# Modulation products sent in turn to two pairs of output rows, added by the products that turn them

**Profiler page.** The page is one execution under the profiler, slowest core; times in us unless marked ns, Lnnn a source line. Parts: engine busy times, 40 slices in busy tenths (PEclk is TensorE's granted clock), DMA queues, the critical chain, the costliest instruction groups (busy, mean ns, idle before and its releaser), DMA issues.

```text
span 1598.9 us, 32139 instructions
## 1 busy us (share of the span) xinstructions
PE 1533.3 (96%) x14083; PEld 1349.5 (84%) x14083; DVE 797.0 (50%) x1492; ACT 335.7 (21%) x712; POOL 273.4 (17%) x145
## 2 busy tenths in 40 slices
PE   7999999799799899999999999999999999999998
PEld 2667768688698688998888999998999888899997
DVE  2342334655652426667431866522766753186643
ACT  1102133534432301034400121000104430012000
POOL 3404001000000035762200000004466320000000
PEclk9999999899899899999999999999999999999999
DMA  9221330000011534434234444553443323444551
GB/s 361 101 89 69 129 109 3 2 3 19 2 43 68 134 106 158 158 109 152 110 109 155 159 158 167 183 154 106 158 159 125 140 106 122 141 158 163 181 183 41
DMA packets 110907, 191.68 MB, mean 120 GB/s; under 512 B 20888, under 2 KB 27296, under 8 KB 110640
## 3 DMA queue, kind: packets, MB, share of 16 engines
q1 hardware_dynamic: 109776, 188.29, 34.4%
q0 software_dynamic: 960, 1.33, 0.3%
q10 hardware_dynamic: 32, 0.01, 0.0%
HBM read 188.57 MB, written 1.05 MB: 119 GB/s over the span
## 4 chain that ended last, share of the span: by engine, by line
PE 86%; issue 3%; PEld 3%; DVE 3%; DMA 2%; ACT 1%; POOLq 1%; DVEq 1%; ACTq 0%; SPq 0%; PEldq 0%
PE psum L1382 22%; PE psum L1241 15%; PE psum L1216 13%; PE psum L938 6%; PE psum L863 4%; PE psum L1492 3%; PE psum L1237 3%; PEld psum L1511 2%; PE psum L1427 2%; PE psum L1099 2%; PE psum L1511 2%; PE psum L1531 1%; PE psum L1306 1%; PE psum L1350 1%; DMA arena<-in_x 1%
## 5 line engine op out<-in xcount | busy, mean ns | idle before, releaser
L1382 PEld LDWEIGHTS psum<-arena 128*128 128x128 f32 x3136 | 350.5, 192 | 0.1
L1382 PE MATMUL psum<-arena 128*128 128x128 f32 x3136 | 350.5, 274 | 0.0
L1241 PE MATMUL psum<-arena 128*128 128x128 f32 x2240 | 263.8, 277 | 5.3 <-POOLq L846 5.3
L1241 PEld LDWEIGHTS psum<-arena 128*128 128x128 f32 x2240 | 256.9, 193 | 13.8 <-issue 13.6
L1952 ACT ACTIVATE arena<-psum 128x512 f32<-128x512 f32 (+6 forms) x238 | 115.9, 493 | 650.6 <-PE psum L1382 176.7
L1216 PE MATMUL psum<-arena 128*128 128x256 f32 x928 | 202.6, 379 | 0.0
L1216 PEld LDWEIGHTS psum<-arena 128*128 128x128 f32 x928 | 175.3, 189 | 25.6 <-issue 0.3
L817 POOL TENSOR_TENSOR arena<-arena 128x1024 f32<-128x1024 f32 x12 | 28.2, 2352 | 569.7 <-DMA arena<-in_w_in 517.8
L938 PEld LDWEIGHTS psum<-arena 64*64 64x64 f32 x3072 | 92.6, 134 | 7.6 <-issue 5.4
L938 PE MATMUL psum<-arena 64*64 64x64 f32 x3072 | 96.6, 219 | 2.2 <-issue 2.2
L1511 PE MATMUL psum<-arena 128*128 128x256 f32 x336 | 73.4, 379 | 0.8 <-issue 0.8
(11 more groups left out here) (391 smaller groups left out, 1920.8 us busy)
## 6 DMA issues: line engine op xcount, KB each, us to landing
arena<-in_w_in SPq DMA_DIRECT2D x33, 2048.0 KB, 7.7
arena<-in_w_up SPq DMA_DIRECT2D x16, 2048.0 KB, 8.7
arena<-in_w_down SPq DMA_DIRECT2D x16, 2048.0 KB, 8.0
arena<-in_w_out SPq DMA_DIRECT2D x6, 2048.0 KB, 8.2
arena<-in_w_branch SPq DMA_DIRECT2D x6, 2048.0 KB, 7.6
arena<-in_mod_w SPq DMA_DIRECT2D x5, 2048.0 KB, 14.2
arena<-in_w_in SPq DMA_DIRECT2D x3, 1024.0 KB, 6.5
arena<-in_w_in SPq DMA_DIRECT2D x12, 256.0 KB, 4.8
```

The source lines that it names most:

```text
L1241: mm = pe.matmul(b[:, n * P:(n + 1) * P], left[:, k, n * P:(n + 1) * P], right[:, k, :], start=k == 0, stop=k == half - 1)
L1382: mm = pe.matmul(b[:, n * P:(n + 1) * P], left[:, k, n * P:(n + 1) * P], right[:, k, :], start=first and n == 0 and k == 0, stop=last and ...
```

**Old kernel.**

- median of 3 runs: 1602.47 us
- the profiled execution, its time / its span: 1600.96 / 1598.9 us
- TensorE busy: 1533.3 us (96%)
- VectorE, ScalarE, GpSimd busy: 50%, 21%, 17%
- the four modulation blocks (L1461), 64 passes: 29.8 us between 6.8 and 44 us
- the two gate blocks (L1553), 32 passes: 14.1 us between 193.9 and 210.2 us
- a gate chunk's transfer, issue to landing (median, 180 to 215 us): 7.9 us

**Computes.**

```python
mod_lat = jax.nn.silu(c) @ mod_w[l] + mod_b[l]
mod_c = jax.nn.silu(c_ctx) @ mod_w[l] + mod_b[l]
sh_l, sc_l, gt_l = jnp.split(mod_lat, 3, axis=-1)
sh_c, sc_c, gt_c = jnp.split(mod_c, 3, axis=-1)
p_lat = (_layer_norm(h_x) * (1.0 + sc_l[:, None]) + sh_l[:, None]) @ w_in[l]
p_ctx = (_layer_norm(h_ctx) * (1.0 + sc_c) + sh_c) @ w_in[l]
...
new_x = _layer_norm(ALPHA * h_x + gt_l[:, None] * (mix_l @ w_out[l])) * ln_g[l] + ln_b[l]
```

**Modification.** The products for even k go to rows 0 and 1 of the bank, those for odd k to rows 64 and 65. ScalarE copies the two pairs to two SBUF tiles, each starting at partition 0. The transposes that turned a pair become two products with the 2 x 2 identity that accumulate in PSUM, so that the sum of the pairs is formed while they are turned. It is done for the four blocks at the start and for the two of the gate; the second tile of the gate lies in `acc`, which is not in use yet.

```diff
-        grow = rurs
+        grow = (rurs, acc.rearrange("p h c t -> p (h c t)"))
...
-        mrow = take(2 * D)
+        mrow = (take(2 * D), take(2 * D))
...
+        ROW_PAIRS = [slice(0, 2), slice(HALF, HALF + 2)]
...
-                        mm = pe.matmul(b[0:2, :], silu_c[:, k, :], w[:, k, :], start=k == 0, stop=k == KT - 1)
+                        mm = pe.matmul(b[ROW_PAIRS[k % 2], :], silu_c[:, k, :], w[:, k, :], start=k < 2, stop=k >= KT - 2, skip_group_check=True)
...
+                def rows_added(dst, rows, t):
+
+                    for n in range(2):
+                        mm = pe.matmul(dst, rows[n][0:2, t * P:(t + 1) * P], ident[0:2, 0:2], start=n == 0, stop=n == 1)
+                    return mm
...
                 for t in range(2 * KT):
-                    mm = turn(b[:, 2 * t:2 * t + 2], mrow[0:2, t * P:(t + 1) * P])
+                    mm = rows_added(b[:, 2 * t:2 * t + 2], mrow, t)
...
                     for t in range(KT):
-                        mm = turn(b[:, 2 * t:2 * t + 2], grow[0:2, t * P:(t + 1) * P])
+                        mm = rows_added(b[:, 2 * t:2 * t + 2], grow, t)
...
-                    emptied(setup, copy(mrow[0:2, 512 * n:512 * n + 512], bank(setup, f"mod{n}")[0:2, :]))
+                    for x, r in enumerate(ROW_PAIRS):
+                        ins = copy(mrow[x][0:2, 512 * n:512 * n + 512], bank(setup, f"mod{n}")[r, :])
+                    emptied(setup, ins)
```

More of the change, by code:

```diff
@@ L2019, in gain @@
                         tl.wait_filled(act, f"gt{i}_0")
-                        emptied(tl, copy(grow[0:2, 512 * i:512 * i + 512], bank(tl, f"gt{i}_0")[0:2, :]))
+                        for x, r in enumerate(ROW_PAIRS):
+                            ins = copy(grow[x][0:2, 512 * i:512 * i + 512], bank(tl, f"gt{i}_0")[r, :])
+                        emptied(tl, ins)
                     yield
```

**Forecast.** TensorE, busy for 96% of the span, was taken to bound the kernel. First stage 2.3 us plus gate 3 us, carried to the end, gave 5.3 us: 1602.5 becomes 1597 us, range 1590 to 1605.

**Effect.** Run time stayed within half a per cent, up by 0.47%.

| | before | after |
|---|---|---|
| median, 8 runs each | 1597.89 us (1594.9 to 1604.12) | 1608.42 us (1602.49 to 1610.81) |
| ratio after / before | | 1.0047, 95% interval 1.003 to 1.0063 |
| profiled execution, time / span | 1600.96 / 1598.9 us | 1602.49 / 1600.7 us |

The kernel became slower by about half a per cent, 7.5 us by the ratio (the two medians lie 10.5 us apart). The profiled execution after is the fastest of its eight and the one before lies above its median, so the two spans differ by only 1.8 us. The stages around the change are compared here, and not the two ends: in the two traces the kernel after is 5.5 us late at 235 us and 3.9 us late at 490 us, and 2.1 us of that goes between 550 and 568 us, where the change touches nothing and the same 48 passes took 16.3 us in the trace of before, much of it at the lower clock, and 14.2 us in the one after.

A forecast was written before the change was run, and what follows sets the result against it.

The forecast's parts named there:

- The twofold overlap: Modulation blocks: work sent to different column halves overlaps about twofold, so a block falls from 7.03 to about 3.6 us.
- The price of a pass in the turning: Turning of the modulation rows: near 0.06 us a pass, so 64 passes take about 3.7 us, 2.7 more than before.
- The first stage: Four blocks at the start: after the gains, second eviction and longer turning, it keeps 2.3 us.
- The blocks' part of the sum: First stage: third block wins 2.1 us and fourth its full 3.4, 5.5 together; the first two are followed by waits.
- The second eviction: First stage: copying out the second pair of rows costs about 0.5 us beside an eviction of 0.59.
- The gate: Two gate blocks: about 5 us won together, less 0.6 for evictions and 1.4 for 24 more passes, leaving 3 us.
- The wait for the second chunk: Gate: second block's chunk, asked for late, needs about 8 us to land; block starts near 201.4 instead of 203.12.
- The other side: Six blocks: two-row outputs on all 128 input rows do not overlap; about 5 us more, 1607.5; slower had chance 0.06.
- the term that the sum had as certain: Added turning: 2.7 us more in the first stage and 1.4 at the gate, remaining even if the overlap failed.

**Why the prediction was wrong.**

**The main cause.** The kernel became slower because the turning of the modulation's rows from 2 x 128 to 128 x 2 was changed from one transpose for each piece to two products of two passes each. In the first stage that is 64 passes in 11.43 us where 16 transposes had taken 1.1, with the other engines recorded at 0.00 us in every stretch of it, since VectorE has to have the turned rows. At the gate it is 3.73 us instead of 0.66. With this turning alone, on the kernel before, the kernel was slower by 1.0% (16 us). With the pairs of rows kept and only the first pair turned, by transposes, so that the sum is left out, it was faster by 0.43% (7 us). With the pairs of rows kept and each pair turned by transposes, VectorE adding the two, it was faster than before by 0.38% (6 us).

**The twofold overlap: right.** It was read from products with outputs in both halves of the rows, and a block of 16 passes went from 7.03 to 3.60 us, as forecast. The Trainium skill (TensorE: Matmul & The Clock Gate, Part 3) states that small products sent to distinct column groups run together, with 2.38 times for three of them. The trace here agrees, with 7.03/3.60 = 1.95 times for two.

**The price of a pass in the turning: wrong, and the failing step.** A transpose's 0.06 us was put down for a pass of a product with the same operands, which gave 3.7 us for 64. A pass took 0.112 us at the full clock (32 passes in 3.73 us at the gate), which makes 7.3 us. With one product for each piece, and so nothing to accumulate, a pass cost the same 0.113 us, so that the accumulation has no part in it. What may set it shows in the weight loads, of the stretch of the gate's turning after and of the same stretch before (line, engine, operation, shapes, count | busy us, mean ns | idle before):

```profile
L1469 PEld LDWEIGHTS psum<-arena 2*128 2x128 f32 x32 | 3.6, 187 | 0.4 <-issue 0.4
```

```profile
L1427 PEld LDWEIGHTS psum<-arena 2*128 2x128 f32 x8 | 0.6, 137 | 0.4 <-issue 0.4
```

One load of 128 columns for a product is recorded with 187 ns and one for a transpose with 137, a difference of 50 ns, and that is about the difference between the passes (0.112 and 0.066 us). The page of the kernel before already had loads of 192 ns for its 128-column products, so this could have been read ahead. That the load is the limit is argued from these records; no run changed it alone. The Trainium skill (the same page, Part 2, step 1) states that the time of a weight load goes by the number of columns. The loads here agree in that those of two columns (the blocks) are recorded with 85 ns, but at 128 columns it is not the columns alone, as the two rows above show.

**The clock: not in the sum.** All prices were taken at the full clock, and no reason was given for it. The clock fell to 1.2 GHz 2 to 3 us into the turning, with TensorE recorded as busy without a gap, and the 64 passes took 11.43 us instead of 7.3: 4.1 us more. The trace of before already had such a fall at 47.7 us, just behind its 1.1 us of transposes, where 16 larger transposes took 3.56 us and not 1.96; a longer turning was still at work when it came. At the gate the 32 passes stayed at the full clock. It wasn't the idle time between the shortened blocks that did it. With the first three blocks computed twice over the clock was at 1.0 for 9 us ahead of the turning, and it fell within it all the same, which took 12.69 us. With the blocks of before and the new turning alone it fell too. The Trainium skill (the same page, Part 1) states that the clock is set by how busy the engine has been lately. Recorded busy time alone does not tell the level here: it is 2.00 of 2.00 us where the clock stands at 0.50. Why the clock falls in this turning and not in the gate's stays open.

**The first stage: forecast 2.3 us earlier, measured 5.7 later.** The blocks' part of the sum held: 5.5 us forecast, 5.25 measured. The small miss is the third block, at a partly lower clock 5.30 us long instead of 3.60, so that it ended at 33.15, when the tokens that the next transposes need had been ready since 32.74. The second eviction was 0.6 us, as against 0.5. The whole error is the turning's 10.3 us in place of 2.7.

**The gate: forecast 3 us won, measured 0.** Both blocks were 3.43 us shorter, but 3.8 us of it went into waits and 3.1 into the turning (1.4 forecast). The wait for the second chunk was foreseen. The wait of 1.0 us for the first is a slower transfer, seen also with the new turning on the unchanged blocks, and no effect of the pairs. The waits for VectorE, 1.0 and 1.2 us more, were not foreseen: it had less time once TensorE's work beside it had shrunk, and its chain starts behind ScalarE's evictions, which took 1.19 us and not 0.59:

```profile
203.95 1.19 ACT L1959 ACTIVATE arena<-psum 2x512 f32<-2x512 f32 x2 [8.11 <-PE psum L1560]
...
207.14 0.75 DVE L2294 SCALAR_TENSOR_TENSOR arena<-arena 128x512 f32<-128x512 f32 x1 [4.53 <-ACTq L1962]
```

With each pair turned by transposes the gate did win some 3.5 us in its trace.

**The other side.** The way to a slower kernel was sought in an overlap that fails. It came through the term that the sum had as certain. That the forecast for that case, 1607.5 us, lies near the measured 1608.4 is chance: the overlap did not fail.

**What to carry to other kernels.**

When a sum that used to be free in an accumulation is moved into a later step, price that step by rows of the same kind of instruction: a float32 product with a 128-column stationary operand and a moving one of 2 columns was two passes of 0.11 us each here, a transpose of the same piece one of 0.066. Splitting thin products over two column halves pays (7.03 to 3.60 us a block), if the two parts are brought together cheaply; transposes and one small addition on VectorE did it for 1.3 us in the first stage (2.12 - 1.13 for the transposes, 0.27 for the addition), beside 0.6 us for the second eviction. And work made of many tiny products on the critical path should be priced at the lower clock as well.

**What the runs showed of the hardware.**

- Two streams of float32 products over all 128 input rows, with outputs at rows 0 and 64, overlap almost fully: 16 passes of 512 columns in 3.60 us instead of 7.03, with two passes in a row going to the same half each time.
- In the first stage the granted clock falls to 1.2 GHz in a run of passes with a stationary operand of 2 x 128 and a moving one of 2 x 2, 1 to 3 us after it starts, in all four traces with two-pass turning, also where the engine was at full clock and busy for 9 us shortly ahead of it. At the gate 32 such passes in a row ran at the full clock for all their 3.7 us in two traces; in a third it fell just before they ended. In the three traces with transposes it fell as well in the first stage, 0.4 to 1.8 us after they were done, so these runs do not show that the passes are the cause of the fall.
- In the third block the clock differs between executions of code that is the same up to that point: the block took 7.03 us in one trace, 8.72 and 8.43 in two others. A stage of some 7 us can't be compared between two traces without the clock beside it.
